# Retention's query, key and gate products as six units of seven half-size products, and the squares of one norm added on another engine

**Trace summary.** How to read it: one execution, slowest core, us unless ns; L and a number is a source line. 1 busy time by engine, 2 the same in 40 slices (tenths; PEclk the granted TensorE clock), 3 DMA queues, 4 the chain that set the end, 5 groups by cost and what they waited for, 6 DMA issues and landing times.

```text
span 3798.1 us, 47012 instructions
## 1 busy us (share of the span) xinstructions
PE 3309.4 (87%) x17591; PEld 2154.2 (57%) x17591; DVE 2217.7 (58%) x4837; ACT 988.4 (26%) x2229; POOL 1288.6 (34%) x1384
## 2 busy tenths in 40 slices
PE   7999999999999799999989999998778897665655
PEld 4566545555555587788877887765455544111111
DVE  3341263787887687111453267688887436776764
ACT  4452033301101322200442220135432322112212
POOL 1000002237878300000000047655657663333432
PEclk9999999999999899999999999999899999777777
DMA  5439992578898734797313379998879999999998
GB/s 186 155 134 311 328 300 59 171 227 286 273 297 291 253 134 163 247 395 267 139 45 106 139 277 406 412 407 319 323 252 395 411 394 421 421 421 387 421 421 345
DMA packets 355084, 1076.70 MB, mean 283 GB/s; under 512 B 23112, under 2 KB 134164, under 8 KB 309940
## 3 DMA queue, kind: packets, MB, share of 16 engines
q0 software_dynamic: 115120, 565.16, 37.6%
q1 hardware_dynamic: 209168, 477.63, 36.6%
q10 hardware_dynamic: 30580, 31.03, 2.6%
HBM read 1045.43 MB, written 236.98 MB: 338 GB/s over the span
## 4 chain that ended last, share of the span: by engine, by line
PE 35%; DVE 12%; DMA 11%; ACT 3%; issue 3%; POOL 3%; DVEq 0%; ACTq 0%; POOLq 0%
PE bank L3533 8%; PE bank L999 6%; DMA arena<-expert_rows,arena 6%; PE bank L3759 5%; PE bank L3500 5%; DMA ring<-expert_rows,arena 3%; DVE ring L3032 3%; DMA arena<-in_peer_v,arena 2%; PE bank L3463 1%; DVE arena L3032 1%; POOL ring L1745 1%; PE bank L3486 1%; PE bank L3442 1%; DVE arena L2926 1%; POOL arena L1787 1%
## 5 line engine op out<-in xcount | busy, mean ns | idle before, releaser
L3759 PE MATMUL bank<-arena 64*64 64x512 f32 x2520 | 393.4, 701 | 146.4 <-ACT arena L2273 118.2
L3533 PE MATMUL bank<-hT,ring 128*128 128x256 f32 x1536 | 352.5, 387 | 15.3 <-DVE hT L2748 13.1
L3759 PE MATMUL bank<-ring,arena 64*64 64x512 f32 x1256 | 242.7, 808 | 139.7 <-ACT arena L2273 137.1
L1745 POOL DMA_INDIRECT ring<-in_peer_u,arena x256 | 282.5, 1103 | 200.1 <-DVE ring L3032 89.7
L3533 PEld LDWEIGHTS bank<-hT,ring 128*128 128x128 f32 x1536 | 291.6, 193 | 77.9 <-issue 32.0
L3032 DVE SCALAR_TENSOR_TENSOR ring<-ring,xT 128x1024 f32<-128x1024 f32 x256 | 309.4, 1221 | 32.3 <-DMA ring<-in_peer_u,arena 30.5
L1787 POOL DMA_INDIRECT arena<-in_peer_v,arena x240 | 273.7, 1141 | 160.8 <-issue 62.2
L3759 PEld LDWEIGHTS bank<-arena 64*64 64x64 f32 x2520 | 97.8, 148 | 356.8 <-ACT arena L2273 174.1
L2273 ACT ACTIVATE arena<-arena,rstd 128x64 f32<-128x64 f32 x472 | 141.1, 339 | 425.6 <-DVE rstd L3078 419.1
L3032 DVE SCALAR_TENSOR_TENSOR ring<-ring,bank 128x1024 f32<-128x1024 f32 x141 | 171.8, 1220 | 106.4 <-DMA ring<-expert_rows,arena 104.7
L803 POOL TENSOR_TENSOR hT<-hT 128x256 f32<-128x256 f32 (+1 forms) x30 | 34.6, 1154 | 567.6 <-ACT hT L2178 259.4
(11 more groups left out here) (649 smaller groups left out, 6393.9 us busy)
## 6 DMA issues: line engine op xcount, KB each, us to landing
expert_rows<-in_peer_u SPq DMA_DIRECT2D x32, 2048.0 KB, 17.6
expert_rows<-in_peer_v SPq DMA_DIRECT2D x32, 2048.0 KB, 19.2
ring<-in_ada_w SPq DMA_DIRECT2D x24, 2048.0 KB, 12.8
late_weights<-in_mlp_w SPq DMA_DIRECT2D x32, 1024.0 KB, 8.7
ring<-in_mlp_w SPq DMA_DIRECT2D x16, 2048.0 KB, 14.7
ring<-late_weights SPq DMA_DIRECT2D x32, 1024.0 KB, 8.0
ring<-weights_kept SPq DMA_DIRECT2D x32, 1024.0 KB, 14.5
ring<-in_mlp_w ACTq DMA_DIRECT2D x29, 1024.0 KB, 9.0
```

The lines of the kernel that those rows point to most:

```text
L1745: pool.indirect_dma_start(u_row[u % ERING], None, I["peer_u_2"][0], bass.IndirectOffsetOnAxis(idxs[:, u // EXPERTS, u % EXPERTS:u % EXPERT ...
L3533: last = pe.matmul(bank[:, first:first + HALF], w[:, k, c:c + P], y, start=(k == 0), stop=(k == KD - 1))
L3759: last = pe.matmul(banks[2 * r + n][QUADS[r if y == 0 else 1 - r], :], diag[QUADS[r], (v + y) % V_SLOTS, :], v_part(v + y)[QUADS[r], 512 * ...
```

**Old kernel.**

| what | value |
|---|---|
| three timed runs, median (lowest to highest) | 3801.86 us (3801.13 to 3807.18) |
| profiled execution: its own time, and the span of its records | 3799.89 us, 3798.1 us |
| PE busy / DVE / ACT / POOL, whole span | 87% / 58% / 26% / 34% |
| 310 to 660 us (retention): PE granted clock, by stretch | 0.90 to 1.00 |
| 324 to 515 us: share of the DMA engines busy, by stretch | 0.98 to 1.04 as reported |
| 1 MB weight blocks issued by ACT (`ring<-in_mlp_w`), median to landing | 9.0 us |
| 2 MB row copies issued by SP (`expert_rows`), longest to landing | 33.8 us |

**Task.**

```python
z_c = h_c @ w_in
z_l = h_l @ w_in
rq, rk, rv, rg = split(z[..., MLA_IN:], 4)       # 512 columns each
rq, rk = apply_rotary(rq), apply_rotary(rk)      # the 512 tokens alone
rk = rk * DK_R ** -0.5
o = retention_scan(rq, rk, rv, ...)              # both directions, summed
r = head_norm(o) * silu(rg)
...
def rmsnorm(x, g):                               # ahead of every projection
    return x * rsqrt(mean(x * x, axis=-1) + EPS) * g
```

**Modification.** The values come first. Queries, keys and gates become six units of 256 columns, two for each, made as the units of `mlp0` are: per unit 7 products of 4 matmuls over 384 tokens, in place of 8 half products. GpSimd makes the sums of weights, VectorE the sums of tokens (once) and the sums of products; ScalarE drains the first product of each unit. Units 0 to 2 are loaded by SyncE, 3 to 5 by ScalarE's queue while the products run. The rotations stand between units 4 and 5. The gates' Silu is done in place behind the last unit; the logarithms of the decay rates (`lg`) move ahead of the units. The squares of the norm behind `mlp0` (`l1a`) are added by VectorE, five of the six rows inside the last unit of `mlp0`; those of the norm ahead of it (`l0b`) stay on GpSimd and go ahead of the first sums of weights. `norm_sums` now multiplies the added squares of both token blocks before it waits for the last row.

```diff
-    ("z_rq", 8), ("z_rk", 8), ("z_rv", 6),
+    ("z_rv", 6),
+    ("ret_u", 7 * (RET_UNITS - 1)),
     ("rrot", 8),
-    ("z_rg", 8),
+    ("ret_last", 7),
...
+        def ret_products(pe, u):
+
+            s1, s2 = ret_w_sums[u % 2]
+            ret_landed(pe, u)
...
+            product(P1, unit_weights(u, 0, 0), [hT[:, 2 * k, TA] for k in range(4)])
+            product(P2, unit_weights(u, 0, 1), [hT[:, 2 * k + 1, TA] for k in range(4)])
+            product(P6, s2, x_sums[1], w_sum=2, x_sum=2)
+            product(P7, unit_weights(u, 1, 0), x_sums[2], w_sum=3, x_sum=3)
+            product(P5, s1, x_sums[0], w_sum=1, x_sum=1)
+            product(P4, unit_weights(u, 1, 1), [hT[:, 2 * k, TB] for k in range(4)], x_sum=4)
+            product(P3, unit_weights(u, 0, 1), [hT[:, 2 * k + 1, TB] for k in range(4)], fourth=True)
...
+        def ret_sums(dve, u):
...
+            filled(dve, t[P2])
+            emptied(dve, t[P1])
+            drained(plus(c11, P2, c12), t[P2])
...
+            dve.tensor_tensor(unit_weights(u, 0, 1), unit_weights(u, 0, 1), ret_w_sums[u % 2][1], ALU.subtract).then_inc(S("mlp0_sums"), 1)
...
+            for u in range(RET_UNITS):
+                ret_first(act, u)
+                if 1 <= u < RET_UNITS - 2:
+                    ret_load(act, u + 2)
+            for u in range(RET_UNITS - 2, RET_UNITS):
+                emptied(act, ret_ticket(u, P3))
+                for m in range(2):
+                    act.activation(rgT[:, 2 * (u % 2) + m, :], rgT[:, 2 * (u % 2) + m, :], ACT.Silu)
...
+            for u in range(RET_UNITS):
+                if u == RET_UNITS - 1:
                     retention_turns()
...
+                ret_products(pe, u)
...
+            add_squares(pool, "l0b", "l0b_sq", hT, 0, NT)
             mlp0_weight_sums(pool, 0)
-            add_squares(pool, "l0b", "l0b_sq", hT, 0, NT)
...
-            add_squares(pool, "l1a", "l1a_sq", hT, 0, NT)
...
+                elif u == UNITS0 - 1:
+                    add_squares(dve, "l1a", "l1a_sq", hT, 0, NT, rows=((), (1,), (2, 3), (4,), (5,))[g])
...
             mlp0_sums(dve, state_tables)
+            add_squares(dve, "l1a", "l1a_sq", hT, 0, NT, rows=(KD - 2,))
...
+            if kd == KD:
+                pe.wait_ge(S("squares_added"), (KD - 2) * (ADDED.index(tag) + 1))
+                for b, (lo, hi) in enumerate(tbs):
+                    pe.matmul(claim(pe, t0 + b)[:, 0:hi - lo], ones[:, :], h[:, 0, lo:hi], start=True, stop=False)
+                pe.wait_ge(S(f"{tag}_sq"), KD)
+                for b, (lo, hi) in enumerate(tbs):
+                    fill(pe.matmul(ps[bank_of[t0 + b]][:, 0:hi - lo], ones[:, :], h[:, KD - 1, lo:hi], start=False, stop=True), t0 + b)
+                return
```

More of the change, by code:

```diff
@@ L478 @@
 UNITS0 = 32
+RET_UNITS = 6
 P1, P2, P6, P7, P5, P4, P3 = range(7)
@@ L537 @@
     ("ada_mla", 2 * ADA_IN_MLA, lambda j: (f"ada{j // 2}", 0), (3, 0)),
-    ("w_in_r", 4, lambda j: (("z_rq", "z_rk", "z_rv", "z_rg")[j], (7, 7, 5, 7)[j]), (3, 0, 1, 2)),
-    ("w_out", 2, lambda j: (("w_out0", 7), ("w_out2", 1))[j]),
-    ("ada1_2", 2, lambda j: ("ada1_2", 0)),
+    ("w_in_rv", 1, lambda j: ("z_rv", 5), (2,)),
+    ("w_in_r", RET_UNITS, lambda u: ("ret_u", 7 * u + P3) if u < RET_UNITS - 1 else ("ret_last", P3), (5, 0, 3)),
+    ("w_out", 2, lambda j: (("w_out0", 7), ("w_out2", 1))[j], (3, 0)),
+    ("ada1_2", 2, lambda j: ("ada1_2", 0), (1, 2)),
     ("mlp0", UNITS0, lambda u: ("mlp0", 7 * u + P3), (5, 0, 3)),
@@ L649, in load_block @@
         def load_block(eng, b, src, extra=0):
-            before = [c for c in range(block0["late"] if b >= block0["late"] and slot_of[b] == NSLOT + 1 else 0, b) if slot_of[c] == slot_of[b]] or [c for c in range(b) if (slot_of[b], slot_of[c]) in ((NSLOT, 2), (NSLOT + 1, 3))]
+            since = max([block0[name] for name in ("mlp0", "late") if block0[name] <= b], default=0) if slot_of[b] == NSLOT + 1 else 0
+            before = [c for c in range(since, b) if slot_of[c] == slot_of[b]] or [c for c in range(b) if (slot_of[b], slot_of[c]) in ((NSLOT, 2), (NSLOT + 1, 3))]
             if before:
@@ L796, in build, with add_squares @@
         ADDED = ("l0a", "l0b", "l1a", "l1b", "mix", "xat", "ffn", "late")
-        def add_squares(eng, what, sq, h, lo, hi, first=0):
+        def add_squares(eng, what, sq, h, lo, hi, first=0, rows=range(1, KD - 1)):
             done = (KD - 2) * ADDED.index(what)
-            for k in range(1, KD - 1):
+            for k in rows:
                 eng.wait_ge(S(sq), first + k + 1)
@@ L821, in norm_sums @@
             t0 = ticket0[f"norm_{tag}"]
+            if kd == KD:
[6 more added lines that the diff above has]
+                return
             for b, (lo, hi) in enumerate(tbs):
                 bank = claim(pe, t0 + b)
-                if kd == KD:
-                    fill(summed_squares(pe, bank, tag, f"{tag}_sq", h, lo, hi), t0 + b)
-                    continue
                 for k in range(kd):
@@ L1033, in build @@
         TW = NT // 2
+        RET_SUMS = 16 + RET_UNITS
         W1_0 = I["mlp_w1"][0].rearrange("(k p) n -> p k n", p=P)
@@ L1042, in build, with ret_load, ret_landed @@
         out_a, out_b = at(21184, TW), rstd
+        W_RET = I["w_in"][0].rearrange("(k p) n -> p k n", p=P)[:, :, MLA_IN:MLA_IN + 4 * RET_W]
+        ret_w_sums = [[x[:, 512 * v:512 * v + 512].rearrange("p (k n) -> p k n", k=4) for v in range(2)] for x in (at(21504, 1024), ring_words[:, 2432:3456])]
+        def ret_load(eng, u):
+            a = (0, 1, 3)[u // 2] * RET_W + 256 * (u % 2)
+            load_block(eng, block0["w_in_r"] + u, W_RET[:, :, a:a + 256])
+        def ret_landed(eng, u):
+            block(eng, block0["w_in_r"] + u, KD, n=256)
@@ new lines, in ret_ticket, with ret_rows, product @@
+        def ret_ticket(u, p):
+            return ticket0["ret_u"] + 7 * u + p if u < RET_UNITS - 1 else ticket0["ret_last"] + p
+        def ret_rows(u):
+            x, i = (rqT, rkT, rgT)[u // 2], u % 2
+            return x[:, 2 * i, TA], x[:, 2 * i, TB], x[:, 2 * i + 1, TA], x[:, 2 * i + 1, TB]
+        def ret_products(pe, u):
+            s1, s2 = ret_w_sums[u % 2]
+            ret_landed(pe, u)
+            def product(p, weights, values, w_sum=0, x_sum=0, fourth=0):
+                t = ret_ticket(u, p)
+                bank = claim(pe, t)
+                if w_sum:
+                    pe.wait_ge(S("mlp0_s"), 3 * u + w_sum)
+                if fourth:
+                    pe.wait_ge(S("mlp0_sums"), 16 + u + 1)
+                for k in range(4):
+                    if u == 0 and x_sum:
+                        pe.wait_ge(S("mlp0_sums"), token_sums(0, 0, k, x_sum) - RET_SUMS)
+                    last = pe.matmul(bank[:, 0:TW], weights[:, k, :], values[k], start=(k == 0), stop=(k == 3))
+                fill(last, t)
+            product(P1, unit_weights(u, 0, 0), [hT[:, 2 * k, TA] for k in range(4)])
[5 more added lines that the diff above has]
+            product(P3, unit_weights(u, 0, 1), [hT[:, 2 * k + 1, TB] for k in range(4)], fourth=True)
@@ new lines, in ret_weight_sums @@
+        def ret_weight_sums(pool, u):
+            s1, s2 = ret_w_sums[u % 2]
+            ret_landed(pool, u)
+            if u >= 2:
+                filled(pool, ret_ticket(u - 2, P3))
+            pool.tensor_tensor(s1, unit_weights(u, 1, 0), unit_weights(u, 1, 1), ALU.add).then_inc(S("mlp0_s"), 1)
+            pool.wait_ge(S("mlp0_s"), 3 * u + 1)
+            pool.tensor_tensor(s2, s1, unit_weights(u, 0, 0), ALU.subtract).then_inc(S("mlp0_s"), 1)
+            pool.tensor_tensor(unit_weights(u, 1, 0), unit_weights(u, 0, 0), unit_weights(u, 1, 0), ALU.subtract).then_inc(S("mlp0_s"), 1)
@@ new lines, in ret_token_sums @@
+        def ret_token_sums(dve, i, which):
+            a, b, c, d = hT[:, 2 * i, TA], hT[:, 2 * i, TB], hT[:, 2 * i + 1, TB], hT[:, 2 * i + 1, TA]
+            if which == 1:
+                dve.tensor_tensor(x_sums[0][i], b, a, ALU.subtract).then_inc(S("mlp0_sums"), 1)
+                dve.wait_ge(S("mlp0_sums"), 2 * i + 1)
+                dve.tensor_tensor(x_sums[1][i], c, x_sums[0][i], ALU.subtract).then_inc(S("mlp0_sums"), 1)
+            elif which == 3:
+                dve.tensor_tensor(x_sums[2][i], c, b, ALU.subtract).then_inc(S("mlp0_sums"), 1)
+            else:
+                dve.wait_ge(S("mlp0_sums"), 8 + i + 1)
+                dve.tensor_tensor(b, x_sums[1][i], d, ALU.subtract).then_inc(S("mlp0_sums"), 1)
@@ new lines, in ret_sums, with plus @@
+        def ret_sums(dve, u):
+            c11, c12, c21, c22 = ret_rows(u)
+            t = [ret_ticket(u, p) for p in range(7)]
+            scale = DK_R ** -0.5 if u // 2 == 1 else 1.0
+            def plus(out, p, x, sign=1.0):
+                return dve.scalar_tensor_tensor(out, ps[bank_of[t[p]]][:, 0:TW], sign * scale, x, ALU.mult, ALU.add)
+            filled(dve, t[P2])
+            emptied(dve, t[P1])
+            drained(plus(c11, P2, c12), t[P2])
+            filled(dve, t[P6])
```

(84 more changed lines are left out.)

**Predicted.** TensorE was taken to bound retention's projections; gains of 15.8 + 2 + 11 + 2 = 31 us, less 3 us for waits coming to the front, gave 3774 us, range 3764 to 3788.

**Outcome.** The kernel now needs 0.67% less time.

With the change the kernel takes 3779.75 us (median of four runs, 3775.72 to 3784.23), against 3801.49 us before, measured beside it (four runs, 3799.69 to 3807.18). The ratio is 0.9933, with a 95% interval of 0.9922 to 0.9945: 21 to 30 us faster.

What follows compares the result with a forecast made beforehand.

Steps and rivals of the forecast that it cites:

- the one that was put first: Retention's queries, keys and gates: 336 instead of 384 TensorE instructions, 48 fewer at 0.33 us, 15.8 us gained on the path.
- The step that the other engines keep up: Retention's units: the 15.8 us hold provided sums of weights and products on other engines keep up, as in `mlp0`.
- The term for the logarithms moved ahead: Behind retention's gates: decays begin 5.5 us after the last gate is drained; estimated 3.5 us with logarithms earlier, gaining 2.
- The term for the norm ahead of the perceptron: Norm starting 0.8 us after its last square at 671.16: first products go ahead of that wait, 2 us booked.
- the 11 us for the norm behind the perceptron: Norm behind `mlp0`: with additions on VectorE, TensorE starts near 1271.7 instead of 1283.03, gaining 11 us.
- The 3 us taken off: Whole kernel: 3 us subtracted from the summed gain for waits that come to the front.
- The rival that was priced: Loads of units 3 to 5 on ScalarE's queue at 45 us each: three 12 us stalls, 3807 us; slower 0.03.

Runs made afterwards that it cites:

- the squares' part alone: Kernel before with `l1a` squares added on VectorE, `l0b` squares ahead of the first sums of weights, and the new `norm_sums`: 3803.12 us beside 3803.49 us.

**Why the prediction was right, and where its steps failed.**

The main cause of the measured 21 to 30 us is the one that was put first. Queries, keys and gates cost TensorE 48 of 384 matmul instructions less, and retention's products, which run without a gap, take 158.2 us instead of 173.7 us. That is 15.5 us; the prediction had 15.8 us from 48 x 0.33 us. The step that the other engines keep up held as well: TensorE has no idle time inside the units. With retention's units as the only change the same 15.5 us came out, and the kernel took 3793.39 us beside 3803.49 us.

The term for the logarithms moved ahead held: 2 us forecast, 2.4 us measured between the end of the products and the first decay.

The term for the norm ahead of the perceptron, 2 us, held against the kernel before: the first root comes 1.5 to 2.6 us sooner behind the last square. But it was read too narrowly. With retention's units alone GpSimd waited 9.71 us for the perceptron's first weights before it added the squares, TensorE waited 6.51 us for GpSimd, and the root came 9.6 us behind the last square. With the additions put first, and the added squares multiplied before the last wait, it came 2.2 us behind it. Without the new order, then, the norm would have taken 7.4 us more.

The step that failed is the 11 us for the norm behind the perceptron. The prediction saw that TensorE could start the norm's products 11 us sooner, and booked all of it on the path. The start of the products did move 11.5 us against the last squares. But the state-space stage waits for ScalarE's scaling, and that moved 5.3 us. ScalarE works through its program in order, and between the root and the scaling stand the copies and squares of 256 memory rows, whose load starts only when the last unit ends and released TensorE 12.65 us later, after 3.77 us of TensorE waiting. With that load left out the scaling came 5.4 us earlier. The rest is the norm's own: its first root comes 4.68 us behind its first product, where it was 3.79 us. The prediction looked at who ended the wait of the next instruction, and not at the second input that had been hidden behind the slow one.

The 3 us taken off for "waits that come to the front" were right in kind and too small in size: this one wait is over 5 us. No row stood behind the 3 us, so it is in part luck that the forecast of 3774 us lies within 3 to 6 us of the two measured medians.

Up to the state-space stage the account closes. Against the profile of the kernel before that began retention at the same low clock (0.58 in its first 4 us; a second profile had 1.00), 15.5 us, 2.4 us, 2.6 us and 5.3 us, with 0.9 us between the first decay and the last square that nobody booked, make 26.7 us, counted from retention's first product. Against the mean of two profiles of the kernel before it is 25 us. The forecast had 28 us there.

What stays open is the way from there to the end. For the whole change the 25 us arrive (22 and 26 us in two comparisons). For its parts they do not: the kernel with the retention units as its only change started that stage 15 us earlier and was 10 us faster, and the kernel before with only the additions of squares changed started it 5 us earlier and took 3803.12 us beside 3803.49 us, no measurable gain. Two profiles of the same kernel differ by 4 us in that stretch, which covers some of it. The two kernels that had the units but left the norm behind the perceptron as it was took 847.3 us between the first and the last row of the first expert table, against 839.9 and 844.0 us before. Why these two are long there was not found.

The rival that was priced, late weights on ScalarE's queue, did not occur (three stalls of 12 us on top of 3774 us would have been 3810 us, not 3807). Ahead of the sums of weights of each of these units GpSimd waited for TensorE to release its buffers, not for a transfer. The rival's condition was gone: it had the loads run against row copies, but in the change no row copy is issued before 485.29 us, because SyncE first waits for a ring slot that the last unit frees. The three loads, issued from 389.68 to 425.80 us, landed in 5.3 to 11.4 us.

**What to carry to other kernels.**

When a wait on the path is shortened, look for every other input that the next in-order engine must have first, and compare their arrival with the new time: the gain ends at the second-latest one. When a stage ends earlier, the loads that the following stage needs may not come earlier with it; work that does not need them goes ahead of work that does. The parts of a change are not worth their sum when one takes away a wait that the other would bring to the front.

**What the runs showed of the hardware.**

A load of 1 MB issued from SyncE into a busy stretch took 12.65 us from its issue to the release of TensorE in the change, and 12.9 us with the squares' part alone (1268.23 to 1281.17); the DMA engines' busy share from 1248 to 1262 us of the change was 1.03 as reported. The three 1 MB loads on ScalarE's queue tell more. The first took 11.4 us to land, and SyncE's queue moved 1.44 MB in that time; the other two had the engines to themselves and took 5.8 and 5.3 us. The Trainium skill, "DMA: Bandwidth & Descriptors", section "Issuing engines are not separate DMA queues", says that transfers started by different engines run on the same 16 DMA engines and interleave. The traces agree as far as they go: beside SyncE's transfers a load on a queue of its own took about twice as long.

The additions on VectorE and the table products on GpSimd slowed each other. Timeline of the change, last unit:

```profile
1233.52 0.63 POOL L1804 TENSOR_TENSOR arena<-arena 128x256 f32<-128x256 f32 x1
...
1237.38 1.55 POOL L1809 TENSOR_TENSOR arena<-arena 128x256 f32<-128x256 f32 x1
1237.40 0.95 DVE L807 TENSOR_TENSOR hT<-hT 128x768 f32<-128x768 f32 x1
...
1239.02 1.14 POOL L1804 TENSOR_TENSOR arena<-arena 128x256 f32<-128x256 f32 x1
1239.59 2.66 DVE L807 TENSOR_TENSOR hT<-hT 128x768 f32<-128x768 f32 x2
...
1244.96 0.72 POOL L1809 TENSOR_TENSOR arena<-arena 128x256 f32<-128x256 f32 x1
...
1247.91 0.95 DVE L807 TENSOR_TENSOR hT<-hT 128x768 f32<-128x768 f32 x1
```

With GpSimd idle an addition took 0.95 us (1247.91). Beside GpSimd's products one took 0.95 us too (1237.40), and then the product took 1.55 us instead of 0.72 us; in the pair at 1239.59 the mean was 1.33 us, and the product beside it took 1.14 us instead of 0.63 us. So now one engine pays and now both. The Trainium skill, "SBUF — State Buffer", section "Who interferes with whom", says that a VectorE instruction with two SBUF inputs contends with a GpSimd instruction that reads SBUF. The numbers agree. None of it held up the norm: the last two additions, at 1247.91 and 1251.15, ran with GpSimd idle and took 0.95 and 0.96 us.

TensorE's clock moves single profiles by 1.6 to 1.7 us at a time. The same 64 products of the modulation took 3.63 us at 144.73 in the kernel before, behind 2.45 us of idle time, and 5.22 us at 145.10 in the change, behind 2.52 us; the granted clock from 144 to 152 us was 1.00 and 0.79, so part of them ran at 1.2 GHz. That is 1.6 us of the 2 us by which retention started later in the profiles of the change than in the first of the kernel before. It is no effect of the units: the slow products stand in the squares' part alone too (5.32 us), and not with the retention units alone (3.63 us). The first 4 us of retention's products are a second such place: their granted clock was 0.57 to 0.58 in most profiles and 1.00 in two, and these two stretches are 1.7 us shorter. Before lengths of stages are compared, the granted clock of both has to be looked at.
